# Two layer norms: the first matrix products take the centred operand, and the factor and shift come after

**Profile.** How to read it: one execution, slowest core, us unless ns; L and a number is a source line. 1 busy time by engine, 2 the same in 40 slices (tenths; PEclk the granted TensorE clock), 3 DMA queues, 4 the chain that set the end, 5 groups by cost and what they waited for, 6 DMA issues and landing times.

```text
span 1436.5 us, 27569 instructions
## 1 busy us (share of the span) xinstructions
PE 1339.4 (93%) x11264; PEld 1275.4 (89%) x11264; DVE 909.4 (63%) x1469; ACT 791.4 (55%) x1458; POOL 503.0 (35%) x517
## 2 busy tenths in 40 slices
PE   0689999999999899999789999999998999999997
PEld 0589888888999799999778999999997899999997
DVE  1898476485447578676585448767678435876754
ACT  1255535455564476555567567646467646754643
POOL 0199999687023014022015021404042402140403
PEclk9999989999999999999899999999999999999999
DMA  9356644332355436554323324655553343555551
GB/s 386 116 197 235 220 158 138 133 126 97 98 179 193 132 125 188 187 189 160 121 76 102 132 90 156 203 170 174 161 174 104 106 125 115 168 181 176 176 155 52
DMA packets 63981, 221.91 MB, mean 154 GB/s; under 512 B 8400, under 2 KB 10480, under 8 KB 62832
## 3 DMA queue, kind: packets, MB, share of 16 engines
q1 hardware_dynamic: 63856, 220.15, 47.0%
HBM read 219.06 MB, written 1.05 MB: 153 GB/s over the span
## 4 chain that ended last, share of the span: by engine, by line
PE 78%; POOL 7%; DVE 7%; ACT 3%; DMA 2%; SPq 1%; issue 1%; DVEq 0%; ACTq 0%; POOLq 0%
PE bank L1354 76%; POOL w_ada_late L2577 4%; DVE arena L2128 3%; POOL arena L2579 2%; DVE weights_lo L2120 2%; PE bank L1357 2%; DMA raw_weights<-in_weights 1%; ACT arena L1708 1%; ACT weights_hi L1714 1%; SPq L1306 1%; SPq L1337 1%; ACT residual L1708 0%; POOL arena L2620 0%; POOL arena L2575 0%; DMA w_ada_late<-in_w_late 0%
## 5 line engine op out<-in xcount | busy, mean ns | idle before, releaser
L2120 DVE TENSOR_TENSOR weights_lo<-raw_weights,weights_hi 128x1024 fp32r<-128x1024 f32 (+1 forms) x367 | 457.3, 1249 | 301.1 <-ACT weights_hi L1714 300.5
L1714 ACT CAST weights_hi<-raw_weights 128x1024 fp32r<-128x1024 f32 (+1 forms) x367 | 379.9, 1037 | 434.8 <-PE bank L1354 411.0
L1354 PE MATMUL bank<-hin_hi,weights_hi 128*128 128x256 f32 (+1 forms) x1832 | 542.7, 296 | 16.7 <-POOL hin_lo L2553 11.0
L1354 PE MATMUL bank<-hin_lo,weights_hi 128*128 128x256 f32 (+1 forms) x1832 | 528.6, 289 | 0.0
L1354 PE MATMUL bank<-hin_hi,weights_lo 128*128 128x256 f32 (+1 forms) x1832 | 528.1, 288 | 0.0
L1354 PEld LDWEIGHTS bank<-hin_hi,weights_hi 128*128 128x128 f32 x1832 | 353.6, 193 | 27.3 <-issue 17.0
L1354 PEld LDWEIGHTS bank<-hin_lo,weights_hi 128*128 128x128 f32 x1832 | 352.5, 192 | 2.2 <-issue 1.5
L1354 PEld LDWEIGHTS bank<-hin_hi,weights_lo 128*128 128x128 f32 x1832 | 353.1, 193 | 0.0
L1354 PE MATMUL bank<-u_hi,weights_hi 128*128 128x272 f32 (+1 forms) x1056 | 312.6, 296 | 0.2
L1354 PE MATMUL bank<-u_hi,weights_lo 128*128 128x272 f32 (+1 forms) x1056 | 302.9, 287 | 0.0
L1354 PE MATMUL bank<-u_lo,weights_hi 128*128 128x272 f32 (+1 forms) x1056 | 302.7, 287 | 0.0
(11 more groups left out here) (125 smaller groups left out, 1110.2 us busy)
## 6 DMA issues: line engine op xcount, KB each, us to landing
raw_weights<-in_weights SPq DMA_DIRECT2D x343, 512.0 KB, 3.6
w_ada_late<-in_w_late SPq DMA_DIRECT2D x32, 512.0 KB, 4.0
raw_weights<-in_weights SPq DMA_DIRECT2D x24, 384.0 KB, 3.0
arena<-in_w_early SPq DMA_DIRECT2D x8, 1024.0 KB, 11.9
arena<-in_bias SPq DMA_DIRECT2D x8, 256.0 KB, 2.6
residual<-in_x SPq DMA_DIRECT2D x1, 1024.0 KB, 13.7
out_x<-residual SPq DMA_DIRECT2D x8, 128.0 KB, 2.0
constants<-in_consts SPq DMA_DIRECT2D x1, 952.0 KB, 5.6
```

The source lines that it names most:

```text
L1354: return e.matmul(dst, left, right, start=start, stop=stop)
L1714: e.copy(unit_hi(i), unit_raw(i)).then_inc(S["split_hi"], 1)
L2120: return e.tensor_tensor(dst, a, b, op)
```

**Starting point.**

| | before |
|---|---|
| median of three runs | 1435.37 us (1433.24 to 1435.65) |
| profiled execution | 1438.32 us, its span 1436.5 us |
| TensorE (PE) busy | 1339.4 us, 93% |
| VectorE (DVE) busy | 909.4 us, 63% |
| ScalarE (ACT) busy | 791.4 us, 55% |
| GpSimd (POOL) busy | 503.0 us, 35% |
| mean granted TensorE clock | 0.977 |
| DMA | 221.91 MB, mean 154 GB/s |

**Computes.**

```python
def layernorm(x, g, b):
    xf = x.astype(jnp.float32)
    mu = jnp.mean(xf, axis=-1, keepdims=True)
    var = jnp.mean(jnp.square(xf - mu), axis=-1, keepdims=True)
    y = (xf - mu) * lax.rsqrt(var + LN_EPS) * g.astype(jnp.float32) + b.astype(jnp.float32)
...
# first block
x = layernorm(DEEPNORM_ALPHA * x + gate_t * mix, ln1_g[l], ln1_b[l])
h = x * (1.0 + scale_f) + shift_f
u = causal_dwconv(h @ w_up[l], conv_ffn[l]) + b_conv_ffn[l]
u_gate, u_val = jnp.split(u, 2, axis=-1)
ffn = (jax.nn.silu(u_gate) * u_val) @ w_down[l]
x = layernorm(DEEPNORM_ALPHA * x + gate_f * ffn, ln2_g[l], ln2_b[l])
...
# second block, two layers
h = jnp.concatenate([meta, x], axis=1)
xn = rms_norm(h, attn_norm[i])
gq, gk, gv, gr, glr, fq, fk, fv, ff = jnp.split(xn @ w_in[i], cuts, axis=-1)
```

**Modification.** Behind the first layer norm three units ("hf": the up-projection of the first feed-forward) and behind the second one six (("attn", 0): the first projections of the second block) take the centred tiles times the gain, without the factor. The part of the operand that comes from the shift stands in two more columns, equal to each other, so that a unit's bank holds the product with the shift beside the tokens. Once the factor is there, VectorE multiplies the bank by it and adds the shift's column (in the second case it then also multiplies by the RMS factor). The combined gain and shift columns are worked out once (fold). The sums of squares go to TensorE in four parts between pieces instead of at once, the splits of further weights wait from the norm's last tiles until the centred operand is split (at_norm), the scaling of the residual by alpha goes from ScalarE to GpSimd (ln_res), and the exponential's table is loaded at a site's first partial sum, and not again behind the attention.

```diff
-RAW_UNITS = 3
+RAW_UNITS = {"hf": 3, ("attn", 0): 6, ("attn", 1): 3, ("ffn", 0): 3, ("ffn", 1): 3}
+LAYER_NORM = {"hf": "ln1", ("attn", 0): "ln2"}
...
     def room(self):
-        return 3 + len(self.parked)
+        return min(3 + len(self.parked), 6)
...
+            if self.at_norm:
+                yield lambda: not self.at_norm
             yield from self.do("split_hi", i)
...
+            if site == "ln1" or site[0] == "down":
+                put("table_exp", site)
...
+        o.at_norm = n == KD - 2 and site in ("ln1", ("down", 0)) or o.at_norm
...
     def rescaled(v, evac):
         def later(n, i):
             o.parked.add(i)
-            yield from need(("rms_rsqrt", v))
+            if v in LAYER_NORM:
+                yield from need(("ln_rsqrt", LAYER_NORM[v]))
+                yield from do("ln_rescale", v, i)
+            if v != "hf":
+                yield from need(("rms_rsqrt", v))
+            if v == ("attn", 0):
+                put("meta_rescale", v, i)
             yield from do("rescale", v, i)
             yield from evac(n, i)
...
     def layer_norm(v):
-        site = "ln1" if v == "ln1" else ("down", 0)
+        site, raw = ("ln1", "hf") if v == "ln1" else (("down", 0), ("attn", 0))
         yield lambda: summed(site)
-        put("table_exp", v)
         for a in range(4):
             yield from do("ln_center", v, a)
-            put("ln_square", v, a)
+            for k in (2 * a, 2 * a + 1):
+                go(raw_ready(raw, k))
+            go(ln_squares(v, a))
         give(("x_sum", site), "ln_center", o.rank[("ln_center", v, 3)])
         yield from grab(("ln_sum", v))
-        yield from need(*[("ln_square", v, a) for a in range(4)])
-        yield from do("ln_sum", v)
+        for a in range(4):
+            yield from need(("ln_square", v, a))
+            yield from do("ln_sum", v, a)
...
         for a in range(4):
+            yield from need(("xr_lo", raw, 2 * a), ("xr_lo", raw, 2 * a + 1))
             yield from do("ln_scale", v, a)
...
+            def ln_rescale(v, i):
+                x = unit_out(i)[:, token_columns(v)]
+                dve.wait_ge("unit", unit_done(i))
+                dve.wait_ge("ln_rsqrt", 2 * at("ln_rsqrt", LAYER_NORM[v]))
+                tt(x, x, RBN, ALU.mult).then_inc(S["ln_rescale"], 1)
...
             def rescale(v, i):
-                dve.wait_ge("unit", unit_done(i))
+                if v == "hf":
+                    x = unit_out(i)
+                    dve.wait_ge("ln_rescale", at("ln_rescale", v, i))
+                    ts(x, x, unit_shift(i), ALU.add).then_inc(S["rescale"], 1)
+                    return
                 dve.wait_ge("rms_rsqrt", 2 * at("rms_rsqrt", v))
-                tt(unit_out(i), unit_out(i), RB, ALU.mult).then_inc(S["rescale"], 1)
+                if v in LAYER_NORM:
+                    x = unit_out(i)[:, token_columns(v)]
+                    dve.wait_ge("ln_rescale", at("ln_rescale", v, i))
+                    stt(x, x, unit_shift(i), RB[:, META:LEN2], ALU.add, ALU.mult).then_inc(S["rescale"], 1)
```

More of the change, by code:

```diff
@@ L260, in weights @@
         for n in range((c1 - c0) // P):
-            self.units.append(dict(source=source, k0=k0, nk=(k1 - k0) // P, c0=c0 + n * P, operand=operand, T=T, evac=evac, n=n))
+            v = operand(0)[1] if operand(0)[0] == "xr_lo" else None
+            self.units.append(dict(source=source, k0=k0, nk=(k1 - k0) // P, c0=c0 + n * P, operand=operand, T=T, evac=evac, n=n,
+                                   raw=v, columns=T + 2 * (v in LAYER_NORM)))
         self.end[tag] = len(self.units)
@@ L471, in raw_tile, with folds @@
     def raw_tile(v, k):
-        if v[1] < LAYERS:
-            yield from do("xr_hi", v, k)
-            yield from do("xr_lo", v, k)
+        yield from do("xr_hi", v, k)
+        yield from do("xr_lo", v, k)
+        if v in LAYER_NORM and k == KD - 1:
+            o.at_norm = False
+    def folds(v):
+        yield from need(*[("late_sum", LATE - 1, KD - 1)], *[("mod", j) for j in range(8, 16)])
+        done = o.end["branch_a" if v == "hf" else "value02"]
+        yield lambda: all(o.finished(j) for j in range(done))
+        for i in range(7):
+            yield from do("fold", v, i)
     def ffn(f, up, down, operand, T, gate_at, value_at):
@@ L508, in evac @@
                 if f == 0:
-                    yield from need(("mod", 16 + n // 2), ("alpha", n))
+                    yield from need(("mod", 16 + n // 2), ("ln_res", n))
                 r = yield from do("down", f, g, n, tile=i)
@@ L526, in ffn @@
                 queue_down(g - 1)
-            if f and g == 0:
-                g0, v = RAW_UNITS, ("ffn", f - 1)
+            if g == 0:
+                v = ("ffn", f - 1) if f else "hf"
+                g0 = RAW_UNITS[v]
                 o.weights(up, 0, D, gate_at * P, (gate_at + g0) * P, raw_operand(v), T, rescaled(v, evac_gate_tile(0, 0)), f"raw{f}")
@@ L868, in layer_norm, with ln_squares, raw_ready @@
                 go(hf_tile(k) if v == "ln1" else ln_tile(k))
+    def ln_squares(v, a):
+        yield from do("ln_square", v, a)
+    def raw_ready(v, k):
+        yield from need(("fold", v, 6))
+        yield from raw_tile(v, k)
     def hf_tile(k):
-        yield from do("ln_out", "ln1", k)
+        side = "even" if k % 2 == 0 else "odd"
+        put(f"x_hi_{side}", "hf", k)
         if k >= 4:
-            yield from need(("x_lo_even" if k % 2 == 0 else "x_lo_odd", "hf", k - 4))
-        yield from need(*[("mod", j) for j in range(8, 16)])
+            yield from need((f"x_lo_{side}", "hf", k - 4))
         yield from do("hf_scale", k)
-        yield from x_split("hf", k)
-        yield from do("alpha", k)
+        yield from need((f"x_hi_{side}", "hf", k))
+        put(f"x_lo_{side}", "hf", k)
+        yield from need(*[("x_lo_even", "hf", j) for j in range(0, KD, 2)])
+        yield from do("ln_res", k)
     def ln_tile(k):
         yield from do("ln_out", "ln2", k)
-        go(raw_tile(("attn", 0), k))
         yield from x_sum("rms", k, True)
@@ L1032, in plan @@
         go(delta_group(g))
+    go(folds("hf"))
+    go(folds(("attn", 0)))
     go(layer_norm("ln1"))
@@ L1116, in early_ap @@
             return arena[:, 4096 * j:4096 * (j + 1)].rearrange("p (k n) -> p k n", n=512)
+        FOLD = {name: late[:, 8 * i:8 * i + 8] for i, name in enumerate(("gain", "shift", "res_gain", "res_shift"))}
+        RBN, META_TMP = late[:, 64:64 + SEQ], late[:, 512:512 + KD * META].rearrange("p (k t) -> p k t", t=META)
         late_ap = late[:, :].rearrange("p (k n) -> p k n", n=256)
@@ L1142, in unit_out, with unit_shift @@
             return bank("unit", i)[:, 0:o.units[i]["T"]]
+        def unit_shift(i):
+            T = o.units[i]["T"]
+            return bank("unit", i)[:, T:T + 1]
         def unit_done(i):
@@ L1174, in two_blocks @@
         rsum = small[:, 80:96]
-        ea = small[:, 96:98]
-        ONE = small[:, 98:99]
-        EPS = {name: small[:, 100 + i:101 + i] for i, name in enumerate(("l2", "rms", "ln"))}
+        ea = prm[:, NPRM:NPRM + 1]
+        ONE = small[:, 99:100]
+        EPS = {name: small[:, 96 + i:97 + i] for i, name in enumerate(("l2", "rms", "ln"))}
         def wide(g, a):
@@ L1255, in scores_after @@
             return at("band_scores", j)
-        x_after = {"h": 0, "oa": unit_count("gate_a"), "hf": unit_count("branch_a"),
+        x_after = {"h": 0, "oa": unit_count("gate_a"), "hf": unit_count("w_o"),
                    ("attn", 0): unit_count("down02"), ("ffn", 0): unit_count("w_out0"),
                    ("attn", 1): unit_count("down12"), ("ffn", 1): unit_count("w_out1")}
+        raw_after = {"hf": unit_count("branch_a"), ("attn", 0): unit_count("value02"), ("ffn", 0): unit_count("gq0"),
+                     ("attn", 1): unit_count("value12"), ("ffn", 1): unit_count("gq1")}
         def raw_done(v):
-            return max(unit_done(i) for i, un in enumerate(o.units) if un["operand"](0) == ("xr_lo", v, 0))
+            return max(unit_done(i) for i, un in enumerate(o.units) if un["raw"] == v)
         def operand_memory(signal, version):
+            if version == "h" or signal == "oa_lo":
+                return XH, XL
             if signal in ("ob_lo", "merged_lo"):
                 return UH, UL
[L1269 to L1275, removed]
+            attention = version[0] in ("attn", "o2")
+            normed = signal not in ("xr_hi", "xr_lo", "u_hi", "u_lo")
+            return (XH, XL) if attention == normed else (UH, UL)
+        u_after = {"merged": unit_count("branch_b")}
         for f in range(LAYERS + 1):
+            u_after[("uf", f, 0)] = raw_done(("ffn", f - 1) if f else "hf")
             for g in range(1, NG):
@@ L1589, in x_sum, with ln_sum @@
                 mm(b[:, 0:T], C("ones"), src, k == summed[0], k == summed[-1]).then_inc(S["x_sum"], 1)
-            def ln_sum(v):
+            def ln_sum(v, a):
                 b = enter("ln_sum", v)
-                for k in range(KD):
```

(93 more changed lines are left out.)

113 lines of the change are left out of this document (52 added, 61 removed).

**Outcome.** New time over old: 0.9897, so faster.

The changed kernel takes 1420.66 us (median of four runs, 1415.08 to 1423.05) against 1435.51 us: 14.85 us less, a ratio of 0.9897 with a 95% interval of 0.9876 to 0.9918. Its profiled execution took 1423.05 us, with a span of 1421.3 us; TensorE is busy for 1332.2 us (94%), VectorE for 921.7 us, ScalarE for 783.7 us, GpSimd for 504.9 us, and the mean granted clock is 0.980.

The account below looks back on a forecast made before the run. TensorE was taken to bound the kernel. Gains of 7.5 us at the first norm and 6.5 at the second, less 4 us for late operands, plus 2 us from table loads, made 12 us: 1423 us, between 1415 and 1431.

Parts of the forecast that it names:

- 5.5 us from early products at the first layer norm: First layer norm: products on centred tiles gain 7.5 us, less 2 us because the normalised operand comes late.
- 4.5 us from those at the second: Second layer norm: products on centred tiles gain 6.5 us, less 2 us taken off for a late operand.
- 2 us from the table loads: Later norms: table loads that leave the chain give back about 2 us.
- a gap of 15.7 us shrinks to 4.2 us: First layer norm: of TensorE's 15.7 us without products, 4.2 us stay open.
- products start at about 493.8 us: First layer norm: first product on centred tiles at about 493.8 us, where the next product had started at 505.29.
- gain 7.5 us: First layer norm: the 15.7 us gap less 4.2 us left open and 4 us for the sums.
- 2 us for a late operand: First layer norm: VectorE's added work makes the normalised operand late, and three early units cover only 8.6 us; costs 2 us.
- the sums: Each layer norm: sums move between pieces but still cost TensorE some 4 us at full clock.
- The prediction named VectorE: Both norms: rescalings and late splits could hold TensorE some 9 us each, time about 1440 us; slower given 0.07.

**Why the prediction was right in its number and wrong in its reason.**

The prediction said 1423 us (1415 to 1431), and 1420.66 us was measured. Its sum was 5.5 us from early products at the first layer norm, 4.5 us from those at the second, and 2 us from the table loads. The runs give another account, and that the sum came out near is luck: a term that was too large, one that was too small and some that were missing made up for each other.

**The main cause is not the early products, which the change is about.** With no early product at either layer norm, and all else as changed, the kernel took 1421.74 us, so 12.8 of the 14.85 us came without them; the ratios, 0.9915 (0.9890 to 0.9940) without and 0.9897 (0.9876 to 0.9918) with them, can't be told apart.

**The largest part that runs show by itself is the table loads.** The change issues the load of the exponential's table at a norm's first partial sum instead of behind its last one, and drops it behind the two attentions, where that table is still loaded. Put alone into the kernel before, this took 8.8 us off (1426.22 us, ratio 0.9941, 0.9916 to 0.9967); taken out of the changed kernel, it cost 4.0 us (1424.71 us). So it is worth 4 to 9 us, and the prediction's 2 us were too few. Before the second feed-forward the mechanism is plain. ScalarE and then TensorE in the kernel before:

```profile
871.69 0.51 ACT L1708 ACTIVATE u_hi<-residual,parameters 128x272 fp32r<-128x272 f32 x1
872.22 1.28 ACT L1717 ACT_TABLE_LOAD   x1
873.51 0.49 ACT L1708 ACTIVATE arena<-bank,small 128x272 f32<-128x272 f32 x1
...
887.52 0.39 PE L1354 MATMUL bank<-hin_hi,weights_hi 128*128 128x272 f32 x1 [0.65 <-DVE hin_lo L2120]
```

The RMS factor starts at the end of the load, and has no other wait; the products wait 0.65 us for its operand at 886.9 us, and not at all after the change. The Trainium skill, page "ScalarE: Activation LUTs", section "What ACT_TABLE_LOAD costs", gives about 1283 ns for the load itself, and the trace agrees with 1.28 us. It adds a drain, about 2.66 us in all for a switch; no drain is seen here, where the load starts 0.02 us behind the instruction before it and the next one 0.01 us behind the load.

This chain alone is about what the prediction counted: 0.65 us before each of the last two feed-forwards, and 0.5 us behind the last product, where the load also stood ahead of the final norm's factor. The larger part is elsewhere. In the second attention the loads' place is worth 2.6 us in the traces (78.0 us in the changed kernel, 80.6 us with them put back, and 78.1 against 80.8 us where only they were moved), but there the load itself delays nothing: put back, it is over 0.34 us before the sum that the factor needs. TensorE's waits in that stage with the loads put back, and then in the changed kernel (what was waited for, us in total, times, the longest):

```profile
PE bank L1399 <- DMA arena<-arena: 3.0, 1, 3.0
PE bank L1402 <- POOL arena L2738: 1.0, 1, 1.0
PE bank L1402 <- ACT arena L2068: 0.6, 1, 0.6
```

```profile
PE bank L1397 <- DMA arena<-arena: 2.6, 1, 2.6
```

A wait of 1.0 us for GpSimd and one of 0.56 us for a copy of ScalarE are gone. The planner counts the load into the factor's chain, and without it puts the instructions of that stage in another order; so this part seems to be the order's, set off by the load's place, and not the load's own time. With the loads put back the traces lose 1.0 us at the start of the second feed-forward, 2.6 us in the second attention, 0.9 us at the start of the third feed-forward and 0.5 us at the end, 5.0 us together.

**First norm: "a gap of 15.7 us shrinks to 4.2 us, products start at about 493.8 us, gain 7.5 us less 2 us for a late operand".** The start was right (492.69 us), and so, nearly, were the sums (taken at 4 us, they cost TensorE 4.7). The step that failed is the 2 us: the delay ate the whole gain. Counted from the end of the last product ahead of the norm, the normalised operand is first multiplied after 17.7 us in the changed kernel and keeps TensorE waiting up to 28.2 us; without the early units it is there after 11.7 us, and products go through. All waits of TensorE over the norm sum to 7.2 us with the early units and 7.3 us without.

The delay has two sources. The prediction named VectorE, and the rescalings and the held-back splits do run there between the scalings of the normalised operand: the four scalings span 9.2 us in the changed kernel and 5.1 us without early units. But the factor itself comes late already. ScalarE makes the early operand's high halves between the squares, and the last of the sums of squares stand behind early products on TensorE. The last four sums and the factor (kept in the memory named w_ada_late) in the changed kernel, then the factor without early units:

```profile
500.52 1.03 PE L1397 MATMUL bank<-arena,constants 128*128 128x256 f32 x4
501.58 0.47 ACT L1751 ACTIVATE w_ada_late<-bank,small 128x256 f32<-128x256 f32 x1 [3.74 <-PE bank L1397]
```

```profile
493.75 0.47 ACT L1751 ACTIVATE w_ada_late<-bank,small 128x256 f32<-128x256 f32 x1 [2.02 <-PE bank L1397]
```

That is 12.1 us after the last product against 7.5 us, 4.6 us later before VectorE rescales anything. With six early units in place of three the kernel took 1419.73 us: the waits for the operand fell to 2.3 us, and one of 1.8 us for the low part of a weight tile came in. So the timed runs resolve no gain from early units at this norm.

What the norm did gain has two parts as well. The stage took 201.6 to 202.1 us in four traces (0 to 3.4 us of it at 1.2 GHz), 204.3 us in the changed kernel's and 203.6 us with six units (6.8 us), against 205.9 us before (10.2 us). Without early units the wait for the normalised operand is 4.26 us, and 6.58 us before; ScalarE now makes its high part straight from the scaled tile, instead of gain and shift first and the split after, which fits these 2.3 us but was not tried alone. The sixteen sum matmuls took 3.72 us at full clock, and 5.41 us before; these 1.7 us are the clock's. With the loads moved alone both are as before, 6.57 and 5.41 us.

**Second norm: "4.5 us".** Here the early units do shorten the stage. Among the changed kernel and its variants it takes 126.0 to 127.6 us in the four traces that have them and 130.4 and 128.6 us in the two that don't; at the same 13.7 us of low clock it is 126.9 to 127.6 against 130.4 us, some 3 us apart. That is near the prediction's term, but the timed medians, 1420.63 us without and 1420.66 us with them, don't resolve it. Behind this norm lie six units and the RMS factor, so VectorE's extra work seems to have time to be done before the next operand is due (this was not tried by itself); behind the first norm three units were all there was.

**The same, at one clock.** The mean granted clock of each run is on record beside its time. Within a kernel the time falls by about 1.05 us for each 0.001 of clock (53 runs, correlation -0.84). Brought to a clock of 0.982 by that slope, as an estimate good to some 1.5 us each, the means are:

| kernel | us at a clock of 0.982 |
|---|---|
| before | 1432.5 |
| after | 1421.2 |
| no early units, first norm | 1418.3 |
| no early units, second norm | 1425.9 |
| no early units at either | 1422.6 |
| six early units, first norm | 1420.2 |
| table loads put back | 1425.9 |
| table loads alone | 1425.9 |

By this estimate the early units give 4.7 us at the second norm, where the prediction said 4.5, and cost 2.9 us at the first, where it expected to gain 5.5; together they give 1.4 of the 11.3 us between before and after. The loads give 4.7 us (put back) to 6.6 us (alone), and what is left without early units and loads is 3.3 us. The estimate fails where an edit itself moves the clock, and the runs can't tell that.

**A term that was missing.** The two later feed-forwards became 0.7 and 0.9 us shorter in every kernel that lays u, one of the two operand memories, out with 274 elements to a tile for the shift's two columns (see below).

**Open.** 4.0 us by putting the loads back and 8.8 us by moving them alone leave a doubt of some 5 us between the parts, of 2 us by the estimate at one clock. The direct split of the scaled tile, the residual's scaling on GpSimd, the swap of the two operand memories and the hold on the weights' splits were never taken away by themselves. With TensorE's instructions the same, the part ahead of the first norm alone differed by 5.4 us between executions, and each norm's stage moves by 2 to 3 us with the clock; the parts of 1 to 3 us rest on traces, one for each kernel, and not on timed differences.

**What to carry to other kernels.**

Before you split an operand in two to start products early, ask what that holds up of the operand that comes after: here the norm's own sums stood behind the early products on TensorE and the rescalings between the scalings on VectorE, and both came back as waits of the same length as soon as the three early units ran out. Look on the chain to each factor for what need not be there, such as a table load behind the last sum; it repeats at every norm. And when a change has several parts, a right total says nothing about the parts: take each away, and look at the clock of the runs that you compare.

**What the runs showed of the hardware.**

The products of a feed-forward with 272 columns follow each other at 126.1 ns where the tiles of their operand lie 272 elements apart, and at 125.1 ns where they lie 274 apart (means of some 520 and 780 intervals under 135 ns between products from u in the second feed-forward, before and after; from hin, 272 apart in both kernels, 126.0 ns). The third feed-forward shows the same, 126.0 and 125.05 ns. With 256 columns it goes the other way: 118.3 ns before and 118.9 ns from u after. The layout was not changed by itself, and why it matters was not tried.

The same TensorE instructions ran from the first product to product 2161 in 407.4 to 412.8 us, from one profiled execution to the next; the kernel before and the one with only the table loads moved, which have the same instructions on every engine up to there, took 412.8 and 407.6 us. The granted clock in that part was 0.97 or 0.98 on average, and TensorE's periods at 1.2 GHz lay at other times in each.
